# A streaming encoder layer on eight cores: the first chunk's products in pairs, sums of squares on GpSimd, key weights split ahead of the rotations

**Profile.** The page is one execution under the profiler, slowest core; times in us unless marked ns, Lnnn a source line. Parts: engine busy times, 40 slices in busy tenths (PEclk is TensorE's granted clock), DMA queues, the critical chain, the costliest instruction groups (busy, mean ns, idle before and its releaser), DMA issues.

```text
span 468.6 us, 7828 instructions; the slowest of 8 cores (459.6 to 468.6 us)
## 1 busy us (share of the span) xinstructions
PE 445.2 (95%) x3053; PEld 396.7 (85%) x3053; DVE 247.1 (53%) x562; ACT 172.0 (37%) x377; POOL 46.3 (10%) x111
## 2 busy tenths in 40 slices
PE   6998999999998999999999899989999999999994
PEld 5787989897878899766656689969999999999994
DVE  2999692855921098358484650441744443333334
ACT  3554220301510159265856333435422222222224
POOL 2131300501200000100000000000011111111102
PEclk9698999999999799999999999999999999999999
DMA  7960207011038801098000202996877777775001
GB/s 199 306 218 1 92 0 240 36 41 52 0 113 274 287 0 58 5 344 300 0 1 1 90 1 64 312 350 242 286 276 270 256 265 279 264 265 201 0 2 58
DMA packets 23276, 70.85 MB, mean 151 GB/s; under 512 B 2692, under 2 KB 7974, under 8 KB 22600
## 3 DMA queue, kind: packets, MB, share of 16 engines
q1 hardware_dynamic: 23240, 70.36, 44.4%
HBM read 67.97 MB, written 2.38 MB: 150 GB/s over the span
## 4 chain that ended last, share of the span: by engine, by line
PE 77%; DVE 11%; DMA 4%; ACT 4%; SPq 2%; issue 1%; DVEq 0%; ACTq 0%
PE scores L1474 22%; PE scores L1947 18%; PE turned L1958 7%; PE scores L1797 3%; PE scores L1567 2%; PE turned L1474 2%; PE scores L1642 2%; DVE keep L1328 2%; PE turned L1740 2%; PE bank L1958 2%; DMA g_raw<-w_lat 2%; DMA slot<-wstream 2%; DVE g_lo L1062 2%; PE scores L1931 1%; DVE prob L1331 1%; PE bank L1474 1%
## 5 line engine op out<-in xcount | busy, mean ns | idle before, releaser
L1947 PE MATMUL scores<-xn,slot 128*128 128x146 f32 x704 | 91.3, 287 | 0.0
L1947 PEld LDWEIGHTS scores<-xn,slot 128*128 128x128 f32 x704 | 89.2, 189 | 0.0
L1474 PE MATMUL scores<-g_hi,x_hi 128*128 128x416 f32 (+3 forms) x144 | 56.4, 391 | 4.0 <-DVE x_lo L1081 3.9
L1040 ACT ACTIVATE conv<-ext,consts 128x146 f32<-128x146 f32 x44 | 22.2, 508 | 90.1 <-DVE ext L1436 90.1
L1474 PE MATMUL scores<-g_lo,x_hi 128*128 128x416 f32 (+3 forms) x144 | 55.0, 382 | 0.0
L1474 PE MATMUL scores<-g_hi,x_lo 128*128 128x416 f32 (+3 forms) x144 | 54.7, 380 | 0.0
L1435 DVE TENSOR_TENSOR ext<-scores,rstd_row 128x130 f32<-128x130 f32 x44 | 12.9, 293 | 68.8 <-PE scores L1947 68.7
L1958 PE MATMUL turned<-s_ffn,slot 128*128 128x146 f32 x264 | 36.5, 288 | 0.3 <-DVE s_ffn L1451 0.3
L1474 PEld LDWEIGHTS scores<-g_hi,x_hi 128*128 128x128 f32 (+1 forms) x144 | 26.4, 183 | 10.8 <-DVE x_lo L1081 5.8
L1958 PEld LDWEIGHTS turned<-s_ffn,slot 128*128 128x128 f32 x264 | 34.1, 190 | 0.5 <-issue 0.5
L1474 PEld LDWEIGHTS scores<-g_hi,x_lo 128*128 128x128 f32 (+1 forms) x144 | 26.6, 185 | 4.8
(11 more groups left out here) (328 smaller groups left out, 862.5 us busy)
## 6 DMA issues: line engine op xcount, KB each, us to landing
slot<-wstream SPq DMA_DIRECT2D x90, 512.0 KB, 6.0
g_raw<-w_val SPq DMA_DIRECT2D x4, 512.0 KB, 11.3
x_raw<-x SPq DMA_DIRECT2D x4, 512.0 KB, 9.6
mw_raw<-w_mk SPq DMA_DIRECT2D x1, 2048.0 KB, 9.5
mw_raw<-w_mv SPq DMA_DIRECT2D x1, 2048.0 KB, 14.4
g_raw<-w_lat SPq DMA_DIRECT2D x4, 416.0 KB, 8.7
x_raw<-x SPq DMA_DIRECT2D x2, 544.0 KB, 8.8
x_raw<-x SPq DMA_DIRECT2D x4, 256.0 KB, 7.4
```

The costliest lines, as they stand in the source:

```text
L1040: act.activation(conv[:, e, ab], ext[:, e, ab, 0:N], ACT.Identity, bias=const("b_conv", blk), scale=const("w_conv", 3 * blk)).then_inc(tap ...
L1474: mm = pe.matmul(out, l, r_, start=first and k == 0, stop=last and k == 2)
L1947: mm = pe.matmul(bank[2 * (m % 2) + ab][:, 0:N], w[:, kb], xn[:, kb], start=kb == 0, stop=kb == KB - 1)
```

**Starting point.**

| what | before |
|---|---|
| time, median of 3 runs | 468.69 us (468.64 to 493.31) |
| the profiled execution's own time | 470.37 us |
| its span, slowest core (core 2) | 468.6 us |
| spans of the 8 cores | 459.6 to 468.6 us |
| TensorE matmuls busy | 445.2 us, 95% |
| VectorE busy | 247.1 us, 53% |
| ScalarE busy | 172.0 us, 37% |
| GpSimd busy | 46.3 us, 10% |
| share of the ending chain on TensorE | 77% |

**Computes.**

```python
def rmsnorm(x, g):
    xf = x.astype(jnp.float32)
    y = xf * lax.rsqrt(jnp.mean(xf * xf, axis=-1, keepdims=True) + EPS)
    return (y * g.astype(jnp.float32)).astype(x.dtype)
...
h = rmsnorm(x, p['g_mix'])
z = h @ p['w_in']
cq, ckv, kpe, rq, rk, rv, rg, sq, sk, sv = jnp.split(z, IN_SPLIT_POINTS, axis=-1)
...
ckv = rmsnorm(ckv, p['g_kv_lora'])
kpe = rope(kpe[:, :, None, :], pos)[:, :, 0, :]
rk = rope(rk.reshape(B, T, RET_HEADS, RET_DK), pos) * RET_SCALE
```

**Modification.** In the first chunk the two latent products run as a pair: the loop over contraction blocks is outside, and each block is used for both tiles. The two value products do the same, and the chunk's statistics follow the value pair's fourth block. The sum of squares over a chunk's eight blocks moves from VectorE (two reductions and an addition) to GpSimd (three additions). VectorE splits the first chunk's key weights before the rotations, splits the two halves of the second chunk's x after one rotation each, and inverts the row of roots later. The first chunk's key products get banks 5 and 7. The gains are loaded ahead of the other constants, those and the tables come after the value weights, and the key weights arrive in two pieces. There are 30 warm-up matmuls in place of 16. ScalarE copies the first chunk's values before it rounds the second chunk's x. Hunks that only put `bank_of(n)` in place of `n % 4` are left out.

```diff
 GROUP_W = (LAT_W, VAL_W, SK_W)
-GROUP_PIECES = (4, 4, 1)
+GROUP_PIECES = (4, 4, 2)
...
-N_WARM = 16
+N_WARM = 30
+
+
+SK_BANK = (5, 7)
+
+
+def bank_of(n):
+    kind, j, b = PRODUCTS[n]
+    return SK_BANK[b] if kind == "sk" and j == 0 else n % 4
+
+
+def bank_read_before(n):
+
+    return max((i for i in range(n) if bank_of(i) == bank_of(n)), default=None)
...
+        gains_in = sem("gains_in")
         consts_in, tables_in, ident_in, query_w_in, ret_in, cache_in = (
...
             load_x0(0)
-            sp.dma_start(consts[:], io["consts"]).then_inc(consts_in, 16)
+            sp.dma_start(consts[:, 0:KB], io["consts"][:, 0:KB]).then_inc(gains_in, 16)
             load_group(0, 0)
...
                 load_group(0, k)
-            load_group(1, 0)
-            load_group(1, 1)
+            for k in range(4):
+                load_group(1, k)
+            sp.dma_start(consts[:, KB:], io["consts"][:, KB:]).then_inc(consts_in, 16)
+            load_group(2, 0)
+            load_group(2, 1)
             for dst, src in ((cos_k, "cos_k"), (sin_k, "sin_k"), (gkv, "gkv")):
                 sp.dma_start(dst[:], io[src]).then_inc(tables_in, 16)
-            load_group(1, 2)
-            load_group(1, 3)
-            load_group(2, 0)
...
                 n = 2 * j + h
-                if n >= 2:
-                    pool.wait_ge(sq_reduced, n - 1)
+                if j:
+                    pool.wait_ge(sq_summed, j)
                 kb = slice(4 * h, 4 * h + 4)
...
+            def sum_x(j):
+
+                w = CW[j]
+                pool.wait_ge(x_squared, x_pieces(j, 1))
+                pool.tensor_tensor(square[0][:, :, 0:w], square[0][:, :, 0:w], square[1][:, :, 0:w], ALU.add).then_inc(sq_reduced, 1)
+                pool.wait_ge(sq_reduced, 2 * j + 1)
+                pool.tensor_tensor(square[0][:, 0:2, 0:w], square[0][:, 0:2, 0:w], square[0][:, 2:4, 0:w],
+                                   ALU.add).then_inc(sq_reduced, 1)
+                pool.wait_ge(sq_reduced, 2 * j + 2)
+                if j >= 2:
+                    pool.wait_ge(stats_done, j - 1)
+                pool.tensor_tensor(sq_sum[:, j % 2, 0:w], square[0][:, 0, 0:w], square[0][:, 1, 0:w], ALU.add).then_inc(sq_summed, 1)
+
             def decayed_keys(t):
...
-            pool.wait_ge(consts_in, 16)
             for j in range(NCHK):
...
                     square_x(j, h)
+                sum_x(j)
                 if j:
+                    pool.wait_ge(consts_in, 16)
                     for t in TILES[j - 1]:
...
                 else:
-                    pool.wait_ge(sq_reduced, 2 * NCHK)
+                    pool.wait_ge(sq_summed, NCHK)
                 part = m_raw[:, 4 * h:4 * h + 4]
...
                 round_x0(k)
-                act.wait_ge(consts_in, 16)
+                act.wait_ge(gains_in, 16)
                 round_group(0, 2 * k)
...
                 root_latent(j)
+                if j == 0:
+                    for n in products("val", j):
+                        copy_values(n)
                 if j + 1 < NCHK:
...
                     act.activation(m_hi[:], m_raw[:], ACT.Copy).then_inc(m_rounded, 1)
-                for n in products("val", j):
-                    copy_values(n)
                 if j:
+                    for n in products("val", j):
+                        copy_values(n)
                     copy_turned(j - 1)
...
-            def reduce_x(j, h):
-                w = CW[j]
-                n = 2 * j + h
-                dve.wait_ge(x_squared, x_pieces(j, h))
-                if j:
-                    dve.wait_ge(sq_summed, j)
-                dve.tensor_reduce(sq_half[:, h, 0:w], square[n % 2][:, :, 0:w].rearrange("p k n -> p n k"), AX.X,
-                                  ALU.add).then_inc(sq_reduced, 1)
-
-            def sum_x(j):
-                w = CW[j]
-                dve.wait_ge(sq_reduced, 2 * j + 2)
-                if j >= 2:
-                    dve.wait_ge(stats_done, j - 1)
-                dve.tensor_tensor(sq_sum[:, j % 2, 0:w], sq_half[:, 0, 0:w], sq_half[:, 1, 0:w], ALU.add).then_inc(sq_summed, 1)
+            def invert_row(j):
+                dve.wait_ge(stats_rooted, j + 1)
+                own_v(dve.reciprocal(rstd_row[:, j % 2, 0:CW[j]], rstd_row[:, j % 2, 0:CW[j]]))
...
                 dve.wait_ge(stats_rooted, j + 1)
-                dve.reciprocal(rstd_row[:, j % 2, 0:CW[j]], rstd_row[:, j % 2, 0:CW[j]])
                 tiles = slice(2 * j, 2 * j + 2)
...
-            dve.wait_ge(consts_in, 16)
+            dve.wait_ge(gains_in, 16)
             for k in range(4):
+                split_x0(k)
                 split_group(0, 2 * k)
-                split_x0(k)
                 split_group(0, 2 * k + 1)
-            for h in range(2):
-                reduce_x(0, h)
-            sum_x(0)
             for kb in range(KB):
...
+            dve.wait_ge(consts_in, 16)
             for j in range(NCHK):
                 invert_stats(j)
-                for n in products("lat", j):
-                    rotate_keys(n)
-                if j == NCHK - 1:
-                    reduce_memory(0)
                 if j == 0:
...
                         split_group(2, kb)
+                for n in products("lat", j):
+                    rotate_keys(n)
+                    if j == 0:
+                        split_x(1, n)
+                if j == NCHK - 1:
+                    reduce_memory(0)
+                invert_row(j)
                 norm_latent(j)
                 if j + 1 < NCHK:
-                    for h in range(2):
-                        split_x(j + 1, h)
-                        reduce_x(j + 1, h)
-                    sum_x(j + 1)
+                    if j:
+                        for h in range(2):
+                            split_x(j + 1, h)
                 else:
...
                     stack_rotary(j - 1)
+                own_v.settle()
                 for n in products("sk", j):
...
+            def first_products(g):
+
+                hi, lo = x_hi[0], x_lo[0]
+                for kb in range(KB):
+                    if g == 0 and kb % 2 == 0:
+                        pe.wait_ge(x_split, kb // 2 + 1)
+                    pe.wait_ge(g_split, KB * g + kb + 1)
+                    for t in TILES[0]:
+                        mm = thirds(bank[2 * g + t][:, 0:GROUP_W[g]], g_hi[g][:, kb], g_lo[g][:, kb], hi[:, kb, tile(t)],
+                                    lo[:, kb, tile(t)], kb == 0, kb == KB - 1, "x")
+                        if kb == KB - 1:
+                            mm.then_inc(product_done, 1)
+                    if g == 1 and kb == 3:
+                        stats(0)
+
             def product(n):
...
                 g = ("lat", "val", "sk").index(kind)
-                if n >= 4:
-                    product_read(pe, n - 4)
+                if bank_read_before(n) is not None:
+                    product_read(pe, bank_read_before(n))
                 hi, lo = x_hi[j % 2], x_lo[j % 2]
                 for kb in range(KB):
-                    if j == 0 and kb % 2 == 0:
-                        pe.wait_ge(x_split, kb // 2 + 1)
-                    elif kb % 4 == 0:
+                    if j and kb % 4 == 0:
                         pe.wait_ge(x_split, x_pieces(j, kb // 4))
...
                         cols = tile(t)
-                        mm = thirds(bank[n % 4][:, 0:CW[j]], g_hi[g][:, kb, cols], g_lo[g][:, kb, cols], hi[:, kb, 0:CW[j]],
+                        mm = thirds(bank[bank_of(n)][:, 0:CW[j]], g_hi[g][:, kb, cols], g_lo[g][:, kb, cols], hi[:, kb, 0:CW[j]],
                                     lo[:, kb, 0:CW[j]], first, last, "w")
...
                         at = P * (t - 2 * j)
-                        mm = thirds(bank[n % 4][0:m, 0:GROUP_W[g]], g_hi[g][:, kb], g_lo[g][:, kb], hi[:, kb, at:at + m],
+                        mm = thirds(bank[bank_of(n)][0:m, 0:GROUP_W[g]], g_hi[g][:, kb], g_lo[g][:, kb], hi[:, kb, at:at + m],
                                     lo[:, kb, at:at + m], first, last, "x")
...
                 pe.wait_ge(ident_in, 16 * 8)
+                if j == 0:
+                    pe.wait_ge(sk_ready, 2)
                 if j:
...
                 n_tiles = len(TILES[j])
-                for i in range(n_tiles):
-                    product(n + i)
-                    if i == (1 if j == 0 else 0):
-                        stats(j)
-                if j:
+                if j == 0:
+                    first_products(0)
+                    first_products(1)
+                else:
+                    for i in range(n_tiles):
+                        product(n + i)
+                        if i == (1 if j == 1 else 0):
+                            stats(j)
                     for t in TILES[j - 1]:
                         states(t)
-                for i in range(n_tiles, 2 * n_tiles):
-                    product(n + i)
-                if j:
+                    for i in range(n_tiles, 2 * n_tiles):
```

(13 more changed lines are left out.)

**Outcome.** New time over old: 1.0546, so slower.

| what | before | after |
|---|---|---|
| time, median of 4 runs | 468.66 us (467.71 to 493.31) | 493.77 us (493.23 to 494.33) |
| ratio after to before | | 1.0546, interval 1.0510 to 1.0582 |
| the profiled execution's own time | 470.37 us | 493.23 us |
| its span, slowest core | 468.6 us (core 2) | 491.4 us (core 3) |
| VectorE busy | 247.1 us | 237.6 us |

The kernel became 5.5% slower by this timing. One of the four runs before had a time of that size (493.31 us), and all runs after did.

What follows compares the result with a forecast made beforehand. The prediction took TensorE as the limit from 10.49 us on, with 9.1 us lost to operand waits and a reduced clock in the first chunk. Terms -3.2 - 3.5 + 0.5 = -6.2 us took 468.7 to 462.5 us, range 458.5 to 467.0.

Steps and rivals of the forecast that it cites:

- the later chunks are gapless on TensorE already and only shift: Behind the first chunk: TensorE was said to have no gaps there, so those chunks would only move in time; no size given.
- The sum for the stage itself: First chunk's latent, value and key products: -3.2 - 3.5 + 0.5 = -6.2 us, out of 9.1 us said to be lost.
- The latent stage: First chunk's latent pair: six products per arriving block instead of three, mostly done when the last block comes; 3.2 us saved.
- The mechanism named for the clock: First chunk on TensorE: clock granted at 0.53 of full while few products were ready; part of the 9.1 us lost.
- Values and keys: First chunk's value and key products: 3.5 us saved, with reductions off VectorE and key weights split before the rotations.
- GpSimd's additions: Three additions per chunk beside VectorE's splits, said to slow them; 0.5 us back, together with the second x split's placement.
- the late x split: Second x split behind both rotations, which may hold the second chunk; within the 0.5 us back shared with GpSimd's additions.
- The warm-up: Kernel start: more warm-up products, with an earlier first load, may hold the clock; no size of its own.
- The rival named for a slower end: Second chunk: GpSimd's additions stretch VectorE's splits, it starts late, the clock falls again; about 472 us, no separate chance given.

**Why the prediction was wrong.**

The forecast was 462.5 us, with a range of 458.5 to 467.0; the measured time was 493.8, beside 468.7 for the kernel before.

**The main cause of the measured outcome is TensorE's clock, granted at 0.81 of full during the feed-forward part on one or more pairs of cores, in every execution of the changed kernel when it was first timed.** In the profiled one, cores 2 and 3 had it, and the 704 up-projection products took 153.4 us from first to last start there against 128.1 us on core 5. The change did not cause that, as far as the runs can tell. With both kernels on one chip the kernel before took 492.4 us with falls in 11 of 13 executions and the changed kernel 493.2 with falls in 6 of 8; on another chip they took 507.3 and 508.0; on another again, the kernel before fell in only 6 of 25 and took 468.1. That the first timing compared executions that met different chips or moments is inferred from this and not shown.

**The step "the later chunks are gapless on TensorE already and only shift" failed.** With it the forecast took 468.7 us as the starting point and treated everything behind the first chunk as a constant. One of three times of the kernel before was 493.31 us, which already said that the constant has two values 25 us apart. The range up to 467.0 left that value out, and a slowdown of over 2% got a chance of only 0.03. Within the later chunks, too, the step missed: in the second chunk TensorE waited 0.8 us (core 3) for the x split that the change puts behind the rotations, where it does not wait in the kernel before. By means over the cores a microsecond more passed from the start of that chunk to the first product with the core's own x (95.9 us against 94.9).

**The sum for the stage itself failed as well**, which executions without the fall show, both kernels on one chip: 470.4 us against 468.6 to 469.1, a loss of about 1.5 us where a gain of 6.2 had been forecast.

- The latent stage was to save 3.2 us. By means over the 8 cores, from the first latent to the first value product it went from 15.4 to 14.3 us. But 0.8 us of the difference is the statistics, which the change moves behind the first value products, so the latent products themselves gained 0.4 us, and their earlier start another 0.3. The mechanism named for the clock was right in the main: the mean granted clock of the 8 cores from 15 to 20 us rose from 0.59 to 0.95, though three cores fell for a part of the next 10 us (means of 0.83 to 0.90). What the clock gave came back as waits for VectorE's splits (3.3 us in three waits on core 3).
- Values and keys were to save 3.5 us. From the first value product to chunk 1, the second chunk's start, they went from 18.6 to 20.2 us, of which 0.8 is again the statistics; the products themselves got 0.8 us worse. The profile before was read on core 2, the slowest, whose key products met a second clock fall to the 0.5 level (a mean of 0.66 from 40 to 45 us); it needed 20.6 us where the cores' mean was 18.6. Two of the 3.5 us existed on that core alone. In the changed kernel's profile a fall like it came on core 1 instead.
- GpSimd's additions were priced at 0.5 us for slowing the splits, together with the late x split. For its size this term was mis-sized most. With the sums back on VectorE in the changed kernel, cores without the fall were 3.1 us faster on the same chip (461.7 against 464.8 us), and that is the loss left after what VectorE saves on reductions. With the sums alone moved to GpSimd in the kernel before, the time rose by 4.9 us, on a chip where all executions had falls. The overlap did not make a split a little slower; it made the x split wait until the GpSimd addition ended: 1.77 us against 0.69. Eight key blocks took 6.81 us against 3.61, and two latent blocks 4.12 against 1.99. Freed of 3.8 us of reductions, VectorE lost 6.4 us in these three places.
- Even without that cost the forecast gain was not there. With the sums back on VectorE the changed kernel reached chunk 1 2.6 us before the kernel before, not 6.7, and its undisturbed cores ended 1.3 to 1.4 us ahead. That kernel still pays the reductions, so how much the rest would gain without either cost stays open.
- The warm-up was expected to help hold the clock. In the kernel before, 30 products in place of 16 changed nothing in the time (ratio 0.9999), and its clock from 15 to 20 us was still 0.68. With the paired products and 16 warm-up products it was 0.83, with 30 it was 0.95. So the pairs do most of it.

The rival named for a slower end, at 472 us, was that the additions stretch the splits, the second chunk starts late, and the clock falls again there. Its first part came true. But by means over the cores the second chunk started when it did before (44.3 us), and there was no fall there (1.00 on all 8 cores from 45 to 60 us). The 470.4 us of executions without the fall to 0.81 come near its size, and it has nothing to do with 493.8.

**What to carry to other kernels.**

Before work is moved from VectorE to GpSimd, look at what VectorE does at the same time: here its instructions with two SBUF operands waited for the GpSimd addition beside them to end, and two VectorE reductions of 1.9 us each were cheaper here than three GpSimd additions of 2.6, 1.5 and 1.1 us beside the splits. When an 8-core time moves by 5%, compare spans and granted clocks of all cores first, and time both kernels on one chip, before any stage is blamed. Read a stage on several cores: the slowest core's gaps may be its own bad luck, which no change will recover for the others. And when a part moves from one stage to the next, as the statistics did here, compare the stages without it.

**What the runs showed of the hardware that was not expected.**

The fall to 0.81 comes in pairs of cores (0 and 1, 2 and 3, 4 and 5, 6 and 7). In the executions that show a fall, the two cores of a pair have it together. In the first profile after, cores 2 and 3 had it (means of 0.932 and 0.934 over the span) and cores 0 and 1 of the same die stayed at 0.996 and 0.989. The Trainium skill, "TensorE: Matmul & The Clock Gate", section "Seeing it yourself", describes a peak-current limit at 13/16 of the clock that takes a whole die when a third core starts dense matmuls. The level agrees with the 0.81 of these traces. The extent does not: here the measurement shows pairs, and all eight cores of the kernel do dense matmuls in every execution while only some pairs fall.

Its frequency differs widely between chips for one and the same kernel, the one before: 6 of 25 executions, 11 of 13, and 7 of 7, the last with a median of 507.3 us in place of 468.1. On that last chip the profile of the changed kernel shows 0.81 on core 2 from 30 to 50 us already. Each chip was used once, so chip and moment are not told apart. What makes a given pair fall in a given execution was not found.
